# A ring of twelve gathered expert rows instead of eight, written-out heads, and a head's last sums added in the next head

### Which function is being tuned?

```python
PEER_HEADS = 8; PEER_NKEYS = 128; PEER_TOPK = 16; PEER_CHUNK = 128; D_MODEL = 1024; SEQ = 512

def peer_ffn(x, w_query, sub_keys, u_tab, v_tab):
    ...
    def chunk(xb):
        C = xb.shape[1]
        q = (xb @ w_query).reshape(B, C, PEER_HEADS, 2, PEER_HALF)
        s = jnp.einsum('bchpd,hpnd->bchpn', q, sub_keys, preferred_element_type=jnp.float32)
        top_s, top_i = lax.top_k(s, PEER_TOPK)
        ...
        best_s, best_pos = lax.top_k(cand_s, PEER_TOPK)
        ids = jnp.take_along_axis(cand_i, best_pos, axis=-1)
        g = jax.nn.softmax(best_s, axis=-1)
        ...
        u = jnp.take(u_tab, ids, axis=0)
        v = jnp.take(v_tab, ids, axis=0)
        h = jnp.einsum('bcd,bced->bce', xb, u, preferred_element_type=jnp.float32)
        a = jax.nn.gelu(h, approximate=False) * g
        return jnp.einsum('bce,bced->bcd', a.astype(v.dtype), v)

def reference(...):
    ...
        x = layer_norm(DEEPNORM_ALPHA * x + mix, ln1_g[l], ln1_b[l])
        ffn = peer_ffn(x, w_query[l], sub_keys[l], u_tab[l], v_tab[l])
        x = layer_norm(DEEPNORM_ALPHA * x + ffn, ln2_g[l], ln2_b[l])
```

### What was edited?

The ring has 12 buffers instead of 8. The four new ones lie where `xT_lo` and `memT_hi` / `memT_lo` were, the split parts of former inputs that the expert network doesn't read. The diagonal matrices have 12 slots too, and move to free room behind `acc`. Since 12 doesn't divide 16, the buffer goes by the running number of the step, `n % 12`, and heads 1 to 6 are written out in Python instead of looped, on all engines. A head's last `add_sums` stands behind the eighth expert of the next head's first tile; only that of the last head stays at the end.

```diff
 EARLY_GATES = {0: 0, 1: 1, 3: 2}
 WRING = 3
 WBLOCKS = ROUNDS * SEGS
-RING = 8
+RING = 12
+RING_A = 8
 GROUP = 2
 LAMBDA_INIT = 0.8 - 0.6
 LN_EPS = 1e-5
...
         region_a_at = (nc.sbuf_base + 63) // 64 * 64
-        region_b_at = region_a_at + 4 * RING * 2 * D
+        region_b_at = region_a_at + 4 * RING_A * 2 * D
         region_c_at = region_b_at + 4 * REGION_B
-        sb("slab", [P, RING * 2 * D + REGION_B + NB * ROUNDS * T + 16])
+        sb("slab", [P, RING_A * 2 * D + REGION_B + NB * ROUNDS * T + 16])
         def at_offset(name, shape, dt, offset):
             return nc.alloc_sbuf_tensor_at(name, shape, dt, offset=offset)
-        region_a = at_offset("region_a", [P, RING * 2 * D], F32, region_a_at)
-        rows = region_a[:, :].rearrange("p (r c) -> p r c", r=RING)
+        region_a = at_offset("region_a", [P, RING_A * 2 * D], F32, region_a_at)
+        rows = region_a[:, :].rearrange("p (r c) -> p r c", r=RING_A)
+
         w_raw = region_a[:, 0:WRING * D].rearrange("p (j c) -> p j c", j=WRING)
         w_hi = at_offset("w_hi", [P, WRING, D], F32R, region_a_at + 4 * WRING * D)
         w_lo = at_offset("w_lo", [P, WRING, D], F32R, region_a_at + 8 * WRING * D)
...
         o_mx_hi = at_offset("o_mx_hi", [P, ROUNDS, T], F32R, region_a_at + 4 * (at + (NT - 2) * D))
         assert ROUNDS * T == 2 * D
-        assert at + NT * D <= RING * 2 * D
+        assert at + NT * D <= RING_A * 2 * D
...
         at = 0
         acc = part(NT * D).rearrange("p (t d) -> p t d", t=NT)
         assert at <= 2 * FT * T
+        diag = part(RING * P).rearrange("p (e c) -> p e c", e=RING)
+        assert at <= 2 * FT * T
         at = 2 * FT * T
         ln2_gb = part(2 * D).rearrange("p (j d) -> p j d", j=2)
         score = part(NT * 2 * NK).rearrange("p (t u n) -> p t u n", t=NT, u=2)
         onehot = part(2 * TOPK * TOPK).rearrange("p (u e i) -> p u e i", u=2, e=TOPK)
-        diag = part(RING * P).rearrange("p (e c) -> p e c", e=RING)
         w_q = part(2 * D).rearrange("p (u k c) -> p u k c", u=2, k=KD)
         keysT = part(2 * NK).rearrange("p (u n) -> p u n", u=2)
...
         sb("xT_slab", [P, 2 * KD * T + 16])
         xT_hi = at_offset("xT_hi", [P, KD, T], F32R, xT_at)
         xT_lo = at_offset("xT_lo", [P, KD, T], F32R, xT_at + 4 * KD * T)
-        memT_hi = sb("memT_hi", [P, KD * M], F32R)
-        memT_lo = sb("memT_lo", [P, KD * M], F32R)
+        memT_at = (nc.sbuf_base + 63) // 64 * 64
+        sb("memT_slab", [P, 2 * KD * M + 16])
+        memT_hi = at_offset("memT_hi", [P, KD * M], F32R, memT_at)
+        memT_lo = at_offset("memT_lo", [P, KD * M], F32R, memT_at + 4 * KD * M)
+
+
+        late_rows = [at_offset("rows_x", [P, 2, 2 * D], F32, xT_at + 4 * KD * T),
+                     at_offset("rows_m", [P, 2, 2 * D], F32, memT_at)]
+        assert 2 * 2 * D == KD * T == 2 * KD * M
+
+        def row_slot(n):
+            r = n % RING
+            return rows[:, r, :] if r < RING_A else late_rows[(r - RING_A) // 2][:, r % 2, :]
         memTs = [m[:, :].rearrange("p (k m) -> p k m", k=KD) for m in (memT_hi, memT_lo)]
         x1T = at_offset("x1T", [P, KD, T], F32, xT_at)
...
             sp.wait_ge(x1_ready, NT)
             for j in range(2):
                 sp.dma_start(ln2_gb[:, j, :], ln_d[2 + j].partition_broadcast(P)).then_inc(ln2_loaded, 16)
-            with sp.Fori(1, HEADS) as h:
+            for h in range(1, HEADS):
                 sp.wait_ge(query_done, h * 2)
                 sp.dma_start(w_q, w_query_d[h]).then_inc(wq_loaded, 16)
...
                 pool.wait_ge(chosen_ready, h * NT + t + 1)
                 for e in range(TOPK):
-                    if first and e == RING:
+                    if first and e == RING_A:
                         for i in range(NT):
                             pool.wait_ge(x1_ready, i + 1)
...
                         pool.wait_ge(mix_used, NT)
                     pool.sem_inc(pool_begun, 1)
-                    pool.indirect_dma_start(rows[:, e % RING, :], None, uv_d,
+                    pool.indirect_dma_start(row_slot(n), None, uv_d,
                                             bass.IndirectOffsetOnAxis(ap=ids[:, t, e:e + 1], axis=0)
-                                            ).then_inc(row_loaded[e % RING], 16)
+                                            ).then_inc(row_loaded[n % RING], 16)
             for s in range(SEGS):
                 if s >= WRING:
...
             gather_tile(0, 0, True, first=True)
             for t in range(1, NT):
                 gather_tile(0, t, True)
-            with pool.Fori(1, HEADS - 1) as h:
+            for h in range(1, HEADS - 1):
                 for t in range(NT):
                     gather_tile(h, t, True)
             for t in range(NT):
...
                 pe.wait_ge(diag_ready, (h * NT + t) * TOPK + e + 1)
                 if e == 0:
                     pe.wait_ge(vsum_used, h * NT + t + 1)
-                for n in range(2):
-                    mm = pe.matmul(VSUM[t % 2][n][:, :], diag[:, e % RING, :],
-                                   rows[:, e % RING, D + n * 512:D + (n + 1) * 512],
+                n = (h * NT + t) * TOPK + e
+                for c in range(2):
+                    mm = pe.matmul(VSUM[t % 2][c][:, :], diag[:, n % RING, :],
+                                   row_slot(n)[:, D + c * 512:D + (c + 1) * 512],
                                    start=(e == 0), stop=(e == TOPK - 1))
                 mm.then_inc(row_used, 1)
...
             key_scores(0, 0, first=True)
             key_scores(0, 1, first=True)
             experts(0, True, first=True)
-            with pe.Fori(1, HEADS - 1) as h:
+            for h in range(1, HEADS - 1):
                 experts(h, True)
             experts(HEADS - 1, False)
...
                     if e % GROUP == 0:
                         act.wait_ge(row_used, n * GROUP + GROUP)
-                    act.activation(diag[:, e % RING, :], ident, ACT.Copy,
+                    act.activation(diag[:, ((h * NT + t) * TOPK + e) % RING, :], ident, ACT.Copy,
                                    scale=act_w[:, t, e:e + 1]).then_inc(diag_ready, 1)
             def experts(h, ahead, first=False):
...
             copy_keyscores(0, 0)
             copy_keyscores(0, 1)
             experts(0, True, first=True)
-            with act.Fori(1, HEADS - 1) as h:
+            for h in range(1, HEADS - 1):
                 experts(h, True)
             experts(HEADS - 1, False)
             rough_rstd(2 * NT - 1)
...
                         ended = None
                     for e in range(TOPK):
                         g = e // GROUP
-                        dve.wait_ge(row_loaded[e % RING], ((h * NT + t) * (TOPK // RING) + e // RING) * 16 + 16)
-
-                        ins = dve.tensor_tensor_reduce(rows[:, e % RING, 0:D], rows[:, e % RING, 0:D], x1[:, t, :],
+                        n = (h * NT + t) * TOPK + e
+                        dve.wait_ge(row_loaded[n % RING], n // RING * 16 + 16)
+
+                        ins = dve.tensor_tensor_reduce(row_slot(n)[:, 0:D], row_slot(n)[:, 0:D], x1[:, t, :],
                                                        1.0, 0.0, ALU.mult, ALU.add, hid[:, t, e:e + 1])
                         if e % GROUP == GROUP - 1:
                             ins.then_inc(hid_ready, 1)
...
                                 weigh(h, t, g - 1)
                             if first and t == 0 and g == 3:
                                 choose(0, 1)
-                            if t >= 1 and g == 3:
+                            if g == 3 and t >= 1:
                                 add_sums(h, t - 1)
+                            elif g == 3 and h >= 1:
+                                add_sums(h - 1, NT - 1)
                             if not ahead and t >= 1:
                                 if g == 4:
...
                             for piece in PIECES_ENDED.get(e, ()):
                                 choose_piece(*ended, piece)
                     weigh(h, t, TOPK // GROUP - 1)
-                add_sums(h, NT - 1)
             dve.sem_inc(vsum_used, 2)
...
                     norm_x1(t - 1)
             dve.wait_ge(ln2_loaded, 32)
             experts(0, True, first=True)
-            with dve.Fori(1, HEADS - 1) as h:
+            for h in range(1, HEADS - 1):
                 experts(h, True)
             experts(HEADS - 1, False)
+            add_sums(HEADS - 1, NT - 1)
             out_variance(NT - 1)
             out_normalise(NT - 1)
```

### Where does the old version spend its time?

One profiled execution on the slowest core, in us unless ns is written; L12 is line 12 of the kernel. 1 busy time (PEld: TensorE's weight loads), 2 busy tenths in 40 slices (PEclk: granted clock), 3 DMA queues, 4 the chain that ended last, 5 costly groups with the idle time before them and its releaser, 6 DMA issues.

```text
span 2109.7 us, 19436 instructions
## 1 busy us (share of the span) xinstructions
PE 1747.4 (83%) x5248; PEld 937.2 (44%) x5248; DVE 1250.7 (59%) x3045; ACT 494.8 (23%) x1249; POOL 886.2 (42%) x726
## 2 busy tenths in 40 slices
PE   6999999899997797787688678779768887877775
PEld 4667676588875342333233233323323332333232
DVE  8353534533346767666576576657666655766755
ACT  1332414211112222222122122212222221221222
POOL 4333334577764343343343433433334343443442
PEclk9999999999998899998899999889899988988999
DMA  5111110133334899999899989989989997999996
GB/s 192 52 50 50 50 60 30 63 132 110 126 120 180 329 414 410 367 407 381 330 415 417 408 340 406 398 324 422 405 340 406 400 397 312 412 382 376 382 379 266
DMA packets 94099, 603.41 MB, mean 286 GB/s; under 512 B 10704, under 2 KB 11984, under 8 KB 27088
## 3 DMA queue, kind: packets, MB, share of 16 engines
q0 software_dynamic: 73728, 536.90, 63.2%
q1 hardware_dynamic: 20304, 65.80, 8.8%
HBM read 600.56 MB, written 2.10 MB: 286 GB/s over the span
## 4 chain that ended last, share of the span: by engine, by line
PE 51%; DMA 28%; DVE 9%; issue 9%; ACT 2%; POOL 1%; POOLq 0%; ACTq 0%; DVEq 0%; SPq 0%
DMA region_a<-in_uv,ids 28%; PE bank L951 20%; PE bank L596 6%; PE bank L597 6%; PE bank L598 6%; PE bank L921 3%; DVE region_a L1551 3%; PE bank L642 2%; ACT region_b L1109 2%; POOL region_a L521 1%; PE bank L666 1%; PE bank L685 1%; PE bank L941 1%; PE bank L676 1%; PE bank L644 1%
## 5 line engine op out<-in xcount | busy, mean ns | idle before, releaser
L951 PE MATMUL bank<-region_a,region_b 128*128 128x512 f32 x2048 | 1017.1, 639 | 302.5 <-ACT region_b L1109 302.2
L521 POOL DMA_INDIRECT region_a<-in_uv,ids x512 | 547.8, 1070 | 886.1 <-PE bank L951 825.8
L1551 DVE CUSTOM_DVE_ANT_0 region_a<-region_a,oT 128x1024 f32<-128x1024 f32 x512 | 626.1, 1224 | 422.5 <-DMA region_a<-in_uv,ids 388.9
L951 PEld LDWEIGHTS bank<-region_a,region_b 128*128 128x128 f32 x2048 | 399.3, 203 | 887.2 <-issue 557.9
L1109 ACT ACTIVATE region_b<-const,act_w 128x128 f32<-128x128 f32 x512 | 177.5, 394 | 897.1 <-DVE act_w L1519 868.9
L469 POOL TENSOR_SCALAR w_hi<-region_a 128x1024 fp32r<-128x1024 f32 x68 | 74.4, 1094 | 274.8 <-PE bank L598 246.9
L596 PE MATMUL bank<-xT_hi,w_hi 128*128 128x512 f32 x416 | 173.8, 418 | 18.8 <-DVE xT_lo L1201 11.1
L597 PE MATMUL bank<-xT_lo,w_hi 128*128 128x512 f32 x416 | 168.0, 404 | 0.0
L598 PE MATMUL bank<-xT_hi,w_lo 128*128 128x512 f32 x416 | 167.3, 402 | 0.0
L472 POOL TENSOR_TENSOR w_lo<-region_a,w_hi 128x1024 fp32r<-128x1024 f32 x68 | 162.6, 2391 | 5.7
L921 PE MATMUL bank<-x1T,region_b 128*128 128x512 f32 (+1 forms) x256 | 129.5, 598 | 0.7 <-ACT x1T L1076 0.7
(11 more groups left out here) (212 smaller groups left out, 1725.9 us busy)
## 6 DMA issues: line engine op xcount, KB each, us to landing
region_a<-in_w_mix SPq DMA_DIRECT2D x36, 512.0 KB, 3.2
region_a<-in_w_gate SPq DMA_DIRECT2D x24, 512.0 KB, 5.9
region_a<-in_w_out SPq DMA_DIRECT2D x16, 512.0 KB, 3.3
region_b<-in_w_query SPq DMA_DIRECT2D x8, 1024.0 KB, 9.2
region_a<-in_uv,ids POOLq DMA_INDIRECT x512, 8.4
region_b<-in_w_br SPq DMA_DIRECT2D x24, 256.0 KB, 2.7
region_b<-in_xT SPq DMA_DIRECT2D x8, 256.0 KB, 5.3
region_a<-in_x SPq DMA_DIRECT2D x2, 1024.0 KB, 6.8
```

Source lines behind the costliest of these rows:

```text
L521: pool.indirect_dma_start(rows[:, e % RING, :], None, uv_d, bass.IndirectOffsetOnAxis(ap=ids[:, t, e:e + 1], axis=0)).then_inc(row_loaded[ ...
L951: mm = pe.matmul(VSUM[t % 2][n][:, :], diag[:, e % RING, :], rows[:, e % RING, D + n * 512:D + (n + 1) * 512], start=(e == 0), stop=(e == ...
L1551: ins = dve.tensor_tensor_reduce(rows[:, e % RING, 0:D], rows[:, e % RING, 0:D], x1[:, t, :], 1.0, 0.0, ALU.mult, ALU.add, hid[:, t, e:e + 1])
```

### What were the times without the change?

| what | value |
|---|---|
| time, median of 3 | 2105.0 us (2097.84 to 2114.32) |
| profiled execution, its own time | 2111.45 us |
| its span in the trace | 2109.7 us |
| busy TensorE / VectorE / ScalarE / GpSimd | 1747.4 / 1250.7 / 494.8 / 886.2 us |
| granted TensorE clock, mean | 0.934 |
| moved by DMA | 603.41 MB, mean 286 GB/s |
| of it the gathers' queue | 536.90 MB, 63.2% of the 16 DMA engines' span |
| chain that ended last | PE 51%, DMA 28%, DVE 9%, issue 9%, ACT 2% |

### What happened to the run time?

The kernel now needs 5.2% less time.

The changed kernel takes 1994.71 us (median, 1988.32 to 1998.43) against 2105.86 us: ratio 0.9477, 95% interval 0.9456 to 0.9497, 111 us or 5.3% faster. The profiled execution has a span of 1994.2 us. Forecast were 59 us.

The account below looks back on a forecast made before the run. The prediction took the stream of 1 MB gathers as bound by transfers, running dry only at changes of head. From 2105 us it took 66 and 5 us and added 12, giving 2046 us, range 2015 to 2087.

Parts of the forecast that it names:

- more buffers were put at nothing in mid-head: Mid-head: the gather stream is transfer-bound at 414 GB/s, so more buffers can't speed it up; they help only where it runs dry.
- the engines' own work is off the path: Whole kernel: the engines' own work stays the same and off the path, so no time was put on it.
- the seven changes of head: Where one head follows another: 10 us saved at each of six, 6 us at the first, about 66 us.
- The start of the stream: First tile: the longer ring fills earlier, saving 5 us.
- the moved sums and the missing loop's end: At changes of head: both causes of the bandwidth dips go, and four more buffers hide the small delay left; about 66 us.
- The charge for straight-line code: Six written-out heads: some 2 us added per head, 12 us, because the written-out last head ran at 387 GB/s.
- The prediction's way to the other side: Six written-out heads at 387 GB/s plus issue stalls: 90 us lost against 71 gained, 2124 us; slower by over 1%: 0.04.

### Why was the prediction wrong: mid-head taken as full from a good stretch, and four more buffers put at 5 us?

**The main cause.** The change made the kernel 111 us faster (2105.9 to 1994.7 us), and the main cause is how many gathers GpSimd may have ahead of TensorE, 12 instead of 8. With the heads written out and 8 buffers the kernel took 2080.4 us; with 12 buffers, and nothing else changed, 1993.7 us: 87 us. The longer queue keeps the transfers running while the engines behind it pause. Writing the heads out had given 24 us before that, with 8 buffers (2105 to 2080 us). The third part, the moved sums, is worth 38 us with 8 buffers and nothing with 12. So the shares depend on the order: with the sums moved first, the two changes to the heads give 63 us and the four buffers 47.

**The step that failed: more buffers were put at nothing in mid-head.** The prediction said that the stream of gathers is bound by transfers, that in mid-head it runs at 414 GB/s, that more buffers can't speed that up, and that the engines' own work is off the path. 414 GB/s was the window 1440 to 1500 us. Over the six stretches between the changes of head the mean was 404 GB/s, and over the whole stream (730 to 2050 us), the changes included, 385. With 12 buffers the whole stream ran at 420, so 414 wasn't the limit either. Nor was the engines' work off the path: the experts' matmul had 20% of the chain that ended last, and 10% after the change. At 420 GB/s the stream before lost 1320 x (1 - 385/420) = 110 us, of which the seven changes of head, put at 66 us, are three fifths; the rest lay scattered over mid-head, in dips to 350 to 400 GB/s, with a DMA share of 0.93 to 1.00. The page had the sign of it: the slices without a change of head stood at 379 to 417 GB/s, and one reached 422. The start of the stream, put at 5 us, gained about 10 (301 against 355 GB/s in its first 80 us).

**Why 8 buffers were just too few.** A gather has a buffer from its issue to TensorE's release. With 8 buffers and a row every 2.65 us a turn of the ring is 21.2 us; 8.3 us of it go by until the row lands, and for 12.9 us the landed row is held: VectorE's dot product, the pair after it, GELU, weights, the diagonal, the matmul. The fastest landing in that kernel's trace (8 buffers, heads written out, sums in the next head) took 5.5 us, so there were 8.3 - 5.5 = 3 us of queue in hand. GpSimd's pauses are longer than that: in the kernel before, one of 6.5 us in mid-head pulled the bandwidth down to 361 and then 352 GB/s. With 12 buffers the landing takes 18.2 us, so 12 to 13 us are in hand, and a pause of 5.3 us left the bandwidth at 425 and 424 GB/s. The number in hand is an estimate from these durations; that depth is the cause is shown by holding the buffers at 12 and changing only how far GpSimd may run ahead: 12 rows 1994.7 us, 10 rows 1998.3 us, 8 rows 2047.5 us, 6 rows 2656.6 us. The place of the new buffers plays no part, since 12 buffers with 8 rows ahead took 2047.5 us (2039 to 2055) and 8 real buffers 2042.1 us (2038 to 2048). The Trainium skill, "DMA: Bandwidth & Descriptors", section "Bandwidth", lists 341 GB/s for a transfer of 1 MB and 425 GB/s for one of 16 MB. This case agrees in kind: with about three gathers of 1 MB queued the stream ran at 385 to 407 GB/s, with about seven at 420.

**The changes of head were forecast well, for 8 buffers.** The prediction gave 66 us to the moved sums and the missing loop's end, 10 us for each of six changes of head and 6 us for the first. With 8 buffers the two together gave 63 us (2105 to 2042 us): 24 us by writing the heads out, 38 us by moving the sums. One detail was off: only five changes had the loop's end. GpSimd's pause was 11.7 to 15.4 us at these, and 10.4 and 10.2 us at the first and the last. What the prediction missed is that the longer ring makes the moving of the sums superfluous. With 12 buffers the kernel takes 1993.7 us with the sums at the head's end and 1994.7 us with them in the next head. VectorE still waits 6.6 us for them, and GpSimd still stops for 10 us; with 8 buffers such a stop cost 6 us of transfers, with 12 it costs 2.

**The charge for straight-line code has no support.** The prediction added 12 us for it, since the last head, written out already, ran at 387 GB/s. That was no slow stretch: the looped heads (900 to 1900 us) ran at 384 GB/s with their changes of head. Writing the heads out alone gained 24 us, against 21.4 us in five gaps that VectorE had spent at the loop's end, so there is hardly room for a cost, though the interval of 14 to 43 us still allows one of some 7. The last head was short of queue like the others: with 12 buffers it moves 412 GB/s (1800 to 1934 us of the changed kernel), still written out. The prediction's way to the other side, in which written-out heads all run at 387 GB/s and stall on issue and the time is 2124 us, goes with it. VectorE's first row of a new head came 5.7 us after the start of the sums' addition before, and 1.2 us after it with the heads written out. The Trainium skill, "Runtime: NRT & Kernel Launch", section "Instruction fetch mechanics", says that a taken branch out of the fetched window stalls while the target is fetched, and straight code is fetched ahead. The gaps agree, since they stood where the loop went back and nowhere else, and are gone with the loop; the trace doesn't show the fetch itself.

**By terms.** Forecast: 66 us at the changes of head, 5 us for the start, 12 us charged, in sum 59 us. Measured: 63 us for the heads' part at 8 buffers, without any charge, and 47 us for the ring on top of it, of which some 39 us are the mid-head bandwidth (407 to 420 GB/s) and 10 us the start. Of the 52 us between 59 and 111, the missing term of some 39 us and the charge of 12 us make up nearly all; at the start 5 us came on top, and the heads gave 3 us less than their 66.

**What stays open.** That the longer queue carries the transfers over the pauses rests on the windows around single pauses and on the runs by rows ahead. A ring of 12 with the heads still looped wasn't tried, so the share of the writing out at 12 buffers is not measured; with a reserve of 12 us the loop's end may be hidden too. Why TensorE's releases pause in mid-head was taken apart for one pause only, where its half clock was some 1.9 of 6.5 us; no run changes the clock alone.

### What carries over to other kernels?

For a ring that feeds a stream of transfers, count the turn: buffers x time per item = time to landing + time held. If the time to landing is only little over the fastest one in the trace, the queue is nearly empty, every pause downstream shows in the bandwidth, and a few more buffers can be worth more than removing single pauses (here, from the same kernel of 2080.4 us, 87 us against 38 for moving the sums). Take the bandwidth of a stretch as the mean of all of it and compare it with the best slice; a DMA share of 0.98 does not mean that nothing is left. When two remedies cover the same pause, don't add them, and look which one also covers the pauses that you haven't listed.

### What did the runs show of the hardware that I had not expected?

- Indirect gathers of 1 MB in 8 KB rows ran at 423 GB/s for hundreds of microseconds once about seven were queued (18.2 us to landing / 2.48 us each); with about five (13.1 us) the stream's mean was 419 GB/s, and with about three (8.4 us) it was 385 to 407 GB/s, by how often the engines paused.
- The DMA share hardly shows the difference: 1.00 at 407 GB/s against 1.01 at 420 GB/s.
- Where the hardware loop went back to its start, VectorE spent 3.1 to 5.0 us (five times, 21.4 us in all) in which it waited for nothing that the profile shows; with the loop written out there was no such gap, nor where the loop was left.
- Too short a queue feeds on itself: 6 rows ahead instead of 8 took 2657 us instead of 2047, and the holding time grew from 12.9 to 16.0 us. The granted clock fell as well, from 0.97 to 0.82 in 1500 to 1700 us.
- A short wait of TensorE can cost it twice: behind 3.69 us of idling its granted clock was 0.50, and one row's matmul took 3.78 us, while four records took 1.88 us at 1.00.
